# A down projection in two passes: sixteen products with the high half of the weights over four open banks, then eight with the low half

### What does this kernel compute?

```python
xf = rmsnorm(x, P['norm_ffn'][l])
up = xf @ P['w_up'][l]                       # 1024 -> 2 x 2816
upc, ffn_new = causal_dwconv(up, ffn_prev, P['ffn_conv_w'][l])
u, gt = jnp.split(upc, 2, axis=-1)
x = x + (jax.nn.silu(gt) * u) @ P['w_down'][l]   # 2816 -> 1024
```

### What was edited?

In a down slab TensorE waits for `whi` alone. It opens the four banks one after the other with four products each, two hidden tiles by the high and low activations, then waits for `wlo` and goes over the four banks again with two products each, which close them. Each bank is reported as finished after its closing products. The sample's products and the transposes keep their place in the order of the code: the first stand after the first wait, the second in the closing loop. The number of products stays.

```diff
--- before.py
+++ after.py
@@ -1138,8 +1138,7 @@
                         e.wait_ge(free[7], c(free[7]))
                 hi, lo = (raw_hi, raw_lo[0]) if b == NB - 1 and i == STEPS - 1 else (hhi, hlo)
                 for j in range(2):
-                    c.skip(hi_ready[j], 1)
-                    e.wait_ge(lo_ready[j], c(lo_ready[j]))
+                    e.wait_ge(hi_ready[j], c(hi_ready[j]))
                     if sample:
                         for r in range(2):
                             for h in range(2):
@@ -1150,8 +1149,14 @@
                     for k in range(4):
                         bk = DOWN_BANK[b][4 * j + k]
                         e.wait_ge(free[bk], c(free[bk]))
-                        three(psum[:, bk, :], j, k, hi[:, 0, :], lo[:, 0, :], True, False)
-                        ins = three(psum[:, bk, :], j, 4 + k, hi[:, 1, :], lo[:, 1, :], False, True)
+                        for r in range(2):
+                            mm(psum[:, bk, :], whi[j][:, 4 * r + k, :], hi[:, r, :], r == 0, False)
+                            mm(psum[:, bk, :], whi[j][:, 4 * r + k, :], lo[:, r, :], False, False)
+                    e.wait_ge(lo_ready[j], c(lo_ready[j]))
+                    for k in range(4):
+                        bk = DOWN_BANK[b][4 * j + k]
+                        for r in range(2):
+                            ins = mm(psum[:, bk, :], wlo[j][:, 4 * r + k, :], hi[:, r, :], False, r == 1)
                         ins.then_inc(slab_done[j] if k == 3 else fullV[bk], 1)
                         if b <= SAMPLE_MIX and i == STEPS - 3 and k % 2:
                             if j == 0 and k == 1:
```

### What did one profiled run look like?

The page is one execution under the profiler, slowest core; times in us unless marked ns, Lnnn a source line. Parts: engine busy times, 40 slices in busy tenths (PEclk is TensorE's granted clock), DMA queues, the critical chain, the costliest instruction groups (busy, mean ns, idle before and its releaser), DMA issues.

```text
span 3568.6 us, 49379 instructions
## 1 busy us (share of the span) xinstructions
PE 3422.9 (96%) x17978; PEld 2750.2 (77%) x17978; DVE 2133.5 (60%) x3352; ACT 1483.0 (42%) x2822; POOL 1858.5 (52%) x2298
## 2 busy tenths in 40 slices
PE   6899999999999999889999999999999999999997
PEld 5589778887778777777777887777777798778886
DVE  4375535677767524587666753456666675346666
ACT  3544435334563424333455344333334544343333
POOL 0365336666557143555555624455555662456664
PEclk9999999999999999999999999999999999999998
DMA  5220213364331122543433122222223312223332
GB/s 178 89 77 25 95 59 101 96 154 124 112 95 54 60 78 59 189 154 124 130 107 96 47 100 67 67 76 83 83 83 107 95 48 78 77 71 106 96 95 77
DMA packets 445696, 331.16 MB, mean 93 GB/s; under 512 B 18756, under 2 KB 404686, under 8 KB 442614
## 3 DMA queue, kind: packets, MB, share of 16 engines
q1 hardware_dynamic: 445454, 328.00, 30.0%
HBM read 306.43 MB, written 21.73 MB: 92 GB/s over the span
## 4 chain that ended last, share of the span: by engine, by line
PE 76%; DVE 16%; issue 3%; ACT 2%; DMA 2%; SPq 1%; DVEq 0%; POOL 0%; ACTq 0%
PE psum L765 73%; PE psum L769 2%; DVE xT L1882 2%; DVE kkn_y L1885 1%; DVE ws L1882 1%; DVE xlo L1882 1%; DVE sev L2676 1%; DMA wraw<-in_w_up 1%; DVE ffn_at L1885 1%; DVE gka L1882 1%; PE psum L965 1%; DVE stage L1882 1%; DVE cl L2378 0%; ACT ffn_at L1356 0%; DVE ffn_at L1882 0%
## 5 line engine op out<-in xcount | busy, mean ns | idle before, releaser
L651 POOL TENSOR_TENSOR wlo<-wraw,whi 128x256 fp32r<-128x256 f32 x1856 | 1663.8, 927 | 1517.6 <-ACT whi L1356 1514.2
L1356 ACT ACTIVATE whi<-wraw 128x1024 fp32r<-128x1024 f32 x472 | 499.5, 1058 | 1226.6 <-PE psum L765 1092.5
L765 PE MATMUL psum<-raw_hi,whi 128*128 128x512 f32 x1680 | 667.8, 397 | 14.0 <-ACT whi L1356 13.8
L765 PE MATMUL psum<-raw_lo,whi 128*128 128x512 f32 x1680 | 660.7, 393 | 0.0
L765 PE MATMUL psum<-xhi,whi 128*128 128x512 f32 x1344 | 542.3, 404 | 12.1 <-DVE xlo L1882 10.4
L765 PE MATMUL psum<-xlo,whi 128*128 128x512 f32 x1344 | 526.6, 392 | 0.0
L1885 DVE SCALAR_TENSOR_TENSOR ffn_at<-ffn_at,fcw 128x512 f32<-128x512 f32 x320 | 357.6, 1118 | 202.5 <-ACT ffn_at L1356 196.9
L765 PE MATMUL psum<-raw_hi,wlo 128*128 128x512 f32 x1680 | 417.3, 389 | 0.0
L1882 DVE TENSOR_TENSOR xT<-xT,psum 128x512 f32<-128x512 f32 x416 | 285.8, 687 | 181.5 <-PE psum L765 138.4
L765 PEld LDWEIGHTS psum<-raw_hi,whi 128*128 128x128 f32 x1680 | 317.2, 189 | 93.1 <-ACT whi L1356 15.0
L765 PEld LDWEIGHTS psum<-raw_lo,whi 128*128 128x128 f32 x1680 | 317.1, 189 | 68.5 <-issue 1.7
(11 more groups left out here) (352 smaller groups left out, 4714.4 us busy)
## 6 DMA issues: line engine op xcount, KB each, us to landing
wraw<-in_w_up SPq DMA_DIRECT2D x176, 512.0 KB, 3.8
wraw<-in_w_in SPq DMA_DIRECT2D x104, 512.0 KB, 3.9
wraw<-in_w_down SPq DMA_DIRECT2D x88, 512.0 KB, 3.6
wraw<-in_w_out SPq DMA_DIRECT2D x32, 512.0 KB, 3.6
wraw<-in_wq SPq DMA_DIRECT2D x32, 512.0 KB, 3.6
wraw<-in_wo SPq DMA_DIRECT2D x32, 512.0 KB, 3.6
kkn_y<-in_x_prompt SPq DMA_DIRECT2D x4, 2048.0 KB, 10.8
xT<-xT_scratch SPq DMA_DIRECT2D x4, 2048.0 KB, 8.1
```

The source lines that it names most:

```text
L651: ins = e.tensor_tensor(wlo[i][:, k, :], wraw[i][:, k, :], whi[i][:, k, :].bitcast(F32), ALU.subtract)
L765: return e.matmul(out, lhsT, rhs, start=start, stop=stop)
L1356: return e.activation(out, src, func, **k)
```

### How long did it take before?

| what | value |
|---|---|
| time, median of 3 runs (lowest to highest) | 3573.38 us (3570.37 to 3573.74) |
| profiled execution, its own time / its span | 3570.28 us / 3568.6 us |
| TensorE matmul busy | 3422.9 us, 96% |
| GpSimd busy, of it the split to `wlo` | 1858.5 us, 52%; 1663.8 us, 1856 x 927 ns |
| VectorE busy | 2133.5 us, 60% |
| ScalarE busy | 1483.0 us, 42% |
| share of TensorE in the chain that ended last | 76% |
| products that read `hhi` or `hlo` | 3 x 688, with means of 399, 390 and 390 ns |

### Faster or slower?

New time over old: 1.006, so slower.

The changed kernel takes 3592.7 us (median of 4 runs, 3591.47 to 3596.86) against 3573.56 us: ratio 1.006, 95% interval 1.0048 to 1.0072. It is slower by 19 us.

A forecast was written before the change was run, and what follows sets the result against it. TensorE was taken to set the pace where the change acts. 18 us removed less 4 us added gave 14 us net: 3559 us forecast against 3573.56 us, range 3548 to 3571.

The forecast's parts named there:

- A down slab stands still for the low half, 0.33 us each.: Start of down slabs: the low half often comes late; excess weight-load idle 28.7 us over 86 slabs, 0.33 us each.
- 18 us that waiting for the high half alone would remove.: Down slabs: 18 us saved, from 28.7 us excess idle less 4.8 us bank waits and 6 us for activations, start.
- the stricter figure: Idle time before the down products, 14.9 us, as a stricter size of the saving, since overlap hides short gaps.
- What it adds: 4 us.: Down slabs: four banks finish within 1.4 us against VectorE adds of 0.69 us, so come free in bursts; costs 4 us.
- The strongest other way: late adds hold banks 4 and 5, 3582 us.: Blocks where VectorE carries the sample's work: some 30 waits of 0.9 us outweigh the gain, 3582 us; slower: 0.07.
- 3 us for the transposes, 1 us for the last adds of the kernel.: Next block's transposes between banks: the second meets an unread bank, 3 us; the kernel's last adds, 1 us.

### Why was the prediction wrong?

The changed kernel is 19 us slower (ratio 1.006, 1.0048 to 1.0072), where 14 us of gain were forecast. The main cause is the order of the products: the four banks (accumulators) of a down slab all close in its last eight products, so VectorE, which adds them to the residual, finds four at once and then has to wait for the next four, and where it runs late TensorE in turn waits for two of the banks that VectorE has just been given. With the new order and the old wait for the low half the kernel still took 3590.27 us, 18 us over the kernel before; with the sample's scores taken off VectorE the FFN of block 1 loses 1.7 us to the new order instead of 11.4 us; and with two banks that the first slab had not just used, in four steps of block 1 alone, 7.3 us came back.

- **"A down slab stands still for the low half, 0.33 us each."** This step failed first. I read one handover from slab to slab in block 3, between two up slabs (its eight low-half products read `raw_hi`, not `hhi`), and an excess of weight-load idle of 28.7 us, and spread it over 86 slabs. In blocks 2 and 3, half of all down slabs, the idle time before the down products was 0.0 us already, and their FFNs take 381.9 us and 305.7 us before and 381.9 us and 305.1 us after: there was no stop to remove. Of the 56.5 us of weight-load idle 15.3 us lay in block 2, hidden behind matmuls, and the changed kernel has 15.4 us there. The stops were in 16 places, all in the FFNs of blocks 0 and 1 (5.1 and 9.8 us). In the one followed in block 1, ScalarE's copy, and with it GpSimd's split, came late because VectorE did.
- **"18 us that waiting for the high half alone would remove."** TensorE's idle time that went with the wait was 9.7 us (idle put down to "issue" 10.7 to 3.0 us, to the split 8.4 to 6.4 us); the stricter figure, 14.9 us less the 4.8 us for banks, was the right one. But its removal was worth nothing by itself: with the first bank alone opened ahead of the wait, and the others closed in the old rhythm, the time was 3572.86 us against 3571.97 us, ratio 0.9999 (0.9989 to 1.0009). In the step of block 1 looked at, the 1.12 and 0.89 us saved at the start of two slabs came back as 0.93, 0.55 and 1.70 us at the split and the next banks (1.61 us at one bank before). Removed, a wait of the engine that is ahead turned up at the next thing that it shares with the one behind.
- **"What it adds: 4 us."** The mechanism was seen, banks that come free in a burst, but it was weighed where VectorE has time to spare. In block 1, where VectorE also computes the sample's attention scores, its eight adds in one step took 6.53 us without a pause before and 3.19 us, a pause of 2.28 us and 3.19 us after; its waits for TensorE at such adds rose from 5.7 to 14.1 us over five steps, and the FFN of block 1 from 366.9 to 378.3 us. That the order alone, with the old wait, cost 18 us is the measure of this term, put at 4 us.
- **"The strongest other way: late adds hold banks 4 and 5, 3582 us."** Its mechanism, late adds that hold banks which the second slab of a step wants again, is part of what happened, under a chance of 0.07 for any slowdown: two fresh banks in four steps gave 7.3 us back. Its working was not right: waits for the down banks rose only from 4.8 to 10.7 us, in 6 waits and not in some 30; 6.6 us of waits for banks of the up slabs, also released late by VectorE, VectorE's own pauses and a lower clock of TensorE came on top.
- **"3 us for the transposes, 1 us for the last adds of the kernel."** Waits for the bank of the transposes are 3.1 us in 4 waits, and the end of the kernel took 41.1 us in place of 40.0 us, both as estimated. Not seen was the passage from block 2 to block 3: the last adds of block 2 end later, ScalarE's squares with them, and TensorE waits 1.5 us for the sample's bank that ScalarE reads after them. With the new order in blocks 2 and 3 alone this passage took 485.4 us against 483.1 us and the kernel 3576.15 us against 3571.97 us. In the fully changed kernel the passage took 488.2 us, with the same wait and a granted clock of 0.86 around it in place of 1.00; the other 2.8 us go with that clock and one more wait of 0.8 us, as far as single traces tell.

Open is how much of the 19 us is TensorE's lower clock behind the waits rather than the waits themselves. In the stretch of block 1's first steps its granted clock fell from 0.98 to 0.92 on average. In the step with the pause of 2.28 us the clock made most of the pause: with the new order and the old wait TensorE kept its full level in that step, waited 2.17 us for the bank all the same, and VectorE paused 0.21 us. But the clock is not the whole loss. In block 1's first step the clock was full and VectorE paused 1.81 us, and the kernel with the two fresh banks was the faster one in block 1 at the lower mean clock (371.3 us at 0.94, against 375.8 us at 0.96 with the new order and the old wait). No run held the clock and changed the order. The 3.3 us of block 0, where VectorE carries the sample's state update, were not taken apart by a run of their own; the waits for banks there (4.6 us in 3) look the same.

### What carries over to other kernels?

An order that holds several accumulators open until a late operand comes delays the first of them as much as the last: before making it, look whether the engine that empties them has slack in every stage, not in the stage with the cleanest timeline. Find out in which steps a summed idle time lies before dividing it by the number of steps; here it lay in 16 places of two stages, and the one followed to its source was limited by another engine. A wait that shows on the fast engine may be only where it notices the slow one; opening a single accumulator early tests that without touching the rhythm of the rest.

### What did the runs show of the hardware?

TensorE's granted clock dropped within one step. Windows of the changed kernel before and behind the two waits of 2.52 and 2.16 us shown in the step of block 1 (length, busy time of matmuls, weight loads, VectorE, ScalarE and GpSimd, then the clock, the DMA share and GB/s):

```profile
1554.00:1560.00 6.00, 6.00 (x28) 4.99 (x27) 4.79 (x10) 1.86 (x4) 3.01 (x5) 1.00 1.01 413
1566.00:1572.00 6.00, 4.71 (x11) 3.75 (x12) 3.03 (x6) 1.58 (x2) 2.81 (x4) 0.50 0.01 1
```

The clock was at its full level of 2.4 GHz while products ran without a gap and at half, 1.2 GHz, after the two waits with four products between them; the products then followed one another after 0.43 us (starts at 1568.30, 1568.73 and 1569.16 us) in place of 0.227 us. By this, the ten products from 1567.29 us to the first bank that closes took 4.6 us and would have taken some 2.4 us at the full level, an estimate; VectorE, done with its four adds at 1569.67 us, would hardly have paused. The kernel with the new order and the old wait shows it: there the stops in the same step were 0.88 and 2.17 us with eight products between them, the clock stayed at 1.00, and the pause was 0.21 us. The Trainium skill, "TensorE: Matmul & The Clock Gate", Part 1, says that the gate which follows TensorE's activity takes two levels only and that the half level is the default, which activity lifts; the two windows, 1.00 and 0.50, agree.

The whole stretch, before and after:

```profile
1480.00:1650.00 170.00, 152.50 (x655) 122.98 (x654) 134.22 (x240) 55.14 (x99) 93.15 (x108) 0.98 0.44 143
```

```profile
1480.00:1650.00 170.00, 149.36 (x613) 120.18 (x612) 128.29 (x231) 51.10 (x93) 89.80 (x102) 0.92 0.43 139
```

Here TensorE is busy for 152.5 of 170 us and VectorE for 134.2 us, so by share of busy time TensorE looks like the limit; the pauses in the chain of VectorE's work set the time all the same.
